# A recurrent mixer's second token half in reversed order, with one score product for both halves

## The diff under test

The tokens 128 to 255 are laid out in reversed order through the whole first mixer. In a reversed half the later block of a pair lies where the earlier one lies in the first half, so that at each level the 128 columns of a head that are keys (64 of each half) and the 128 that are queries (64 of each half) interleave without overlap: the weighed keys of both halves fill one tile `W[:, 0]`, the weighed queries `W[:, 1]`, and one product of 128 by 128 a head replaces two of 128 by 64. The masks take both diagonal quarters from that product. The running sums for the 256-token level are no longer scanned; they are added up from the 64-token sums at the seventh level. The fox heads' causal masks and sums are turned for the second half, and its outputs are turned back when they are copied to `YT`. The host turns the second half of the input.

```diff
+        def keys(x, B):
+            return runs(x, 0, [[512 + B, 2], [2 * B, 256 // B], [1, B]])
+        def queries(x, B):
+            return runs(x, B, [[512 - B, 2], [2 * B, 256 // B], [1, B]])
+        def borders(x, B):
+            return runs(x, B - 1, [[513, 2], [2 * B, 256 // B], [0, B]])
+        def weighed_keys(x, B):
+            return runs(x, 0, [[B, 2], [2 * B, 256 // B], [1, B]])
+        def weighed_queries(x, B):
+            return runs(x, 512 + B, [[-B, 2], [2 * B, 256 // B], [1, B]])
...
             def h_score(hf, lvl):                         # TensorE
-                A, B = (Kh, Qh) if lvl == 0 else (wbuf[(lvl - 1) % 2],) * 2
-                for t in range(2):
-                    out = take("h_score", hf, lvl, t)
...
-                            x = mm(out[:, h * 64:h * 64 + 64], w, later(m, lvl), True, True)
...
+                W = wbuf[(lvl - 1) % 2]
+                out = take("h_score", hf, lvl, 0)
+                L.wait_ge(S("g_hw"), 8 * hf + lvl)
+                L.wait_ge(S("v_hw"), 8 * hf + lvl)
+                for h in range(4):
+                    x = mm(out[:, h * 128:h * 128 + 128], W[:, 0, h, :], W[:, 1, h, :], True, True)
+                x.then_inc(S("p_hs"), 1)
...
             def f_out(h):                                 # ScalarE; VectorE alike
-                act(by_column(YT[:, h, 0, :]), by_row(banks[bank["f_out", h]][:, 0:256]), ACT.Copy).then_inc(S("a_fyh"), 1)
+                for t in range(2):
+                    x = act(by_column(YT[:, h, 0, :])[:, 2 * t:2 * t + 2, :], half_rows(banks[bank["f_out", h]][:, t * 128:t * 128 + 128], t), ACT.Copy)
+                x.then_inc(S("a_fyh"), 1)
...
-                L.e.tensor_tensor_scan(C64[:, h, :], m64, LG[:, h, :], 0.0, ALU.mult, ALU.add).then_inc(S("v_hc"), 1)
-                L.e.tensor_tensor_scan(C256[:, h, :], ones, LG[:, h, :], 0.0, ALU.mult, ALU.add).then_inc(S("v_hc"), 1)
+                for g in range(2):
+                    dst, src = [x[:, t, 2 * g:2 * g + 2, :].rearrange("p h n -> p (h n)") for x in (C64, LG)]
+                    if t:
+                        dst, src = dst[:, ::-1], src[:, ::-1]
+                    L.e.tensor_tensor_scan(dst, m64, src, 0.0, ALU.mult, ALU.add).then_inc(S("v_hc"), 1)
...
             def h_decay(hf, lvl):                         # VectorE
-                (Wv, Cv, _, _), ref = halves(lvl)
...
-                tt(Wv[:, :, 1, :], Cv[:, :, 1, :], ref, ALU.subtract).then_inc(S("v_hd"), 1)
+                W, B = wbuf[lvl % 2], SIZE[lvl]
...
+                if lvl == 6:
+                    L.wait_ge(S("g_hd"), 8 * hf + 6)
+                    tt(queries(C64, B), queries(C64, B), borders(C64, B), ALU.add).then_inc(S("v_hd"), 1)
...
+                tt(weighed_queries(W, B), queries(C64, B), borders(C64, B), ALU.subtract).then_inc(S("v_hd"), 1)
...
             def h_decay(hf, lvl):                         # GpSimd
-                L.e.tensor_tensor(Wv[:, :, 0, :], ref, Cv[:, :, 0, :], ALU.subtract).then_inc(S("g_hd"), 1)
+                    L.e.tensor_tensor(weighed_keys(W, B), borders(C64, B), keys(C64, B), ALU.subtract).then_inc(S("g_hd"), 1)
...
             def h_weigh(hf, lvl):                         # GpSimd; VectorE alike with queries
-                L.e.tensor_tensor(Wv[:, :, 0, :], Wv[:, :, 0, :], Kv[:, :, 0, :], ALU.mult).then_inc(S("g_hw"), 1)
+                dst, k = (weighed_keys(W, B), keys(Kh, B)) if lvl < 7 else (W[:, 0], Kh[:, 0])
+                L.e.tensor_tensor(dst, dst, k, ALU.mult).then_inc(S("g_hw"), 1)
```

More of the change, by code:

```diff
@@ L27 @@
 NBI = 5
-C_ID, C_CM, C_M64, C_ONE, C_TRI, C_WIN, C_END = 0, 128, 512, 768, 1024, 1280, 1360
+C_ID, C_CM, C_M64, C_CMR, C_TRR, C_TRI, C_WIN, C_END = 0, 128, 512, 768, 896, 1024, 1280, 1360
 P_MIX, P_FFN, P_PLE, P_NA, P_MLP, P_CB, P_CW, P_QG, P_KG, P_END = 0, 16, 32, 48, 64, 80, 168, 432, 433, 434
@@ L258, in stage @@
             hf, lvl = rest
-            for t in range(2):
-                take(("h_score", hf, lvl, t), ("v_hst", hf * 16 + 2 * lvl + t + 1))
+            for t in range(1 if lvl else 2):
+                take(("h_score", hf, lvl, t), ("v_hst", hf * 16 + 2 * lvl + (2 if lvl else t + 1)))
         elif name == "h_far":
@@ L356, in program @@
         ident = CST[:, C_ID:C_ID + 128]
-        ones = CST[:, C_ONE:C_ONE + 256]
+        ones = CST[:, C_TRI + 128:C_TRI + 256]
         tri = CST[:, C_TRI:C_TRI + 256]
@@ L369, in program @@
         TMP = [ar(17920, 2, 256), ar(18432, 2, 256)]
-        Fh, LG, Qh, Kh, C64, C256 = [ar(i * 1024, 4, T) for i in range(6)]
+        Fh, LG, Qh, Kh, C64, C256 = [ar(i * 1024, 2, 4, 128) for i in range(6)]
         GH, VH, ST = ar(6144, 2, 1024), ar(8192, 2, 1024), ar(10240, 4, 384)
@@ L403, in program, with runs @@
         wbuf = [Fh, LG]
[L405 to L414, removed]
+        def runs(x, off, dims):
+            return bass.AP(tensor=x.tensor, offset=x.offset + off, ap=[list(x.ap[0])] + dims)
+        def keys(x, B):
[8 more added lines that the diff above has]
+            return runs(x, 512 + B, [[-B, 2], [2 * B, 256 // B], [1, B]])
         def by_column(ap):
@@ L421, in by_row, with half_rows @@
             return ap.rearrange("p (r c) -> p r c", r=r) if len(ap.shape) == 2 else ap.rearrange("p k (r c) -> p k r c", r=r)
+        def half_rows(ap, t):
+            return by_row(ap, 2)[..., ::-1, ::-1] if t else by_row(ap, 2)
         def fox_small(h):
@@ L509, in sync_engine @@
             L = Lane(eng)
-            xv = a["x"].rearrange("(t p) d -> p t d", p=128)
+            xv = a["xr"].rearrange("(t p) d -> p t d", p=128)
             out = a["out"]
@@ L601, in h_score @@
             def h_score(hf, lvl):
-                A, B = (Kh, Qh) if lvl == 0 else (wbuf[(lvl - 1) % 2],) * 2
-                for t in range(2):
-                    out = take("h_score", hf, lvl, t)
[L605 to L615, removed]
-                            x = mm(out[:, h * 64:h * 64 + 64], w, later(m, lvl), True, True)
-                    x.then_inc(S("p_hs"), 1)
+                if lvl == 0:
+                    L.wait_ge(S("a_hk"), hf + 1)
+                    L.wait_ge(S("v_ws"), rooted_at(("hq", hf, 1)))
+                    for t in range(2):
+                        out = take("h_score", hf, lvl, t)
+                        for h in range(4):
+                            x = mm(out[:, h * 128:h * 128 + 128], Kh[:, t, h, :], Qh[:, t, h, :], True, True)
+                        x.then_inc(S("p_hs"), 1)
+                    return
+                W = wbuf[(lvl - 1) % 2]
+                out = take("h_score", hf, lvl, 0)
+                L.wait_ge(S("g_hw"), 8 * hf + lvl)
+                L.wait_ge(S("v_hw"), 8 * hf + lvl)
+                for h in range(4):
+                    x = mm(out[:, h * 128:h * 128 + 128], W[:, 0, h, :], W[:, 1, h, :], True, True)
+                x.then_inc(S("p_hs"), 1)
             def h_far(hf):
@@ L624, in h_far @@
                 for h in range(4):
-                    x = mm(out[:, h * 128:h * 128 + 128], W[:, h, 0:128], W[:, h, 128:256], True, True)
+                    x = mm(out[:, h * 128:h * 128 + 128], W[:, 0, h, :], W[:, 1, h, :], True, True)
                 x.then_inc(S("p_hs"), 1)
@@ L657, in f_sums @@
                 mm(out[0:8, 0:256], LS[:, 0, :], tri, True, False)
-                mm(out[0:8, 128:256], LS[:, 1, :], tri[:, 0:128], False, True).then_inc(S("p_cn"), 1)
+                mm(out[0:8, 128:256], LS[:, 1, :], CST[:, C_TRR:C_TRR + 128], False, True).then_inc(S("p_cn"), 1)
             def f_score(h):
@@ L707, in spread @@
                 for t in range(2):
-                    x = mm(out[:, t * 128:t * 128 + 128], ones[:, 0:128], (DG0, DG)[n][:, t, :], True, True)
+                    x = mm(out[:, t * 128:t * 128 + 128], ones, (DG0, DG)[n][:, t, :], True, True)
                 x.then_inc(S("p_rb"), 1)
@@ L905, in h_exp @@
                 L.wait_ge(S("g_hd"), 8 * hf + lvl + 1)
-                L.wait_ge(S("v_hd"), 8 * hf + lvl + 1)
-                act(W, W, ACT.Exp).then_inc(S("a_hx"), 1)
+                if lvl < 7:
+                    L.wait_ge(S("v_hd"), 8 * hf + lvl + (2 if lvl == 6 else 1))
+                    act(W, W, ACT.Exp).then_inc(S("a_hx"), 1)
+                    return
+                act(W[:, 0], W[:, 0], ACT.Exp)
+                L.wait_ge(S("v_hd"), 8 * hf + 7)
+                L.wait_ge(S("p_hs"), 10 * hf + 8)
+                act(W[:, 1], C64[:, 1], ACT.Exp).then_inc(S("a_hx"), 1)
             def h_far(hf):
-                L.wait_ge(S("p_hs"), 17 * hf + 17)
+                L.wait_ge(S("p_hs"), 10 * hf + 10)
                 L.wait_ge(S("g_st"), hf + 1)
@@ L929, in h_turn @@
                     c0 = 8 + 4 * hf
-                    act(by_column(YT[:, c0:c0 + 4, 0, :])[:, :, 2 * t:2 * t + 2, :], by_row(out, 2), ACT.Copy).then_inc(S("a_hyh"), 1)
+                    act(by_column(YT[:, c0:c0 + 4, 0, :])[:, :, 2 * t:2 * t + 2, :], half_rows(out, t), ACT.Copy).then_inc(S("a_hyh"), 1)
```

(93 more changed lines are left out.)

## The program it belongs to

```python
def hgrn2_recurrence(q, k, v, log_f):           # s = 256, h = 8, dk = dv = 128, CHUNK = 64
    ...
    def step(state, xs):
        qc, kc, vc, gc = xs
        cum = jnp.cumsum(gc, axis=2)
        o_inter = jnp.einsum('bhtk,bhkv->bhtv', qc * jnp.exp(cum), state)
        rel = jnp.where(tri[:, :, None], cum[:, :, :, None, :] - cum[:, :, None, :, :], -jnp.inf)
        scores = jnp.einsum('bhtk,bhsk,bhtsk->bhts', qc, kc, jnp.exp(rel))
        o_intra = jnp.einsum('bhts,bhsv->bhtv', scores, vc)
        last = cum[:, :, -1:, :]
        new_state = jnp.exp(last[:, :, 0, :])[..., None] * state + jnp.einsum('bhsk,bhsv->bhkv', kc * jnp.exp(last - cum), vc)
        return new_state, o_inter + o_intra
    ...
```

## The kernel as it stood

| | before |
|---|---|
| time, median of 3 runs | 2382.97 us (2382.7 to 2383.0) |
| profiled execution: time / span | 2383.15 us / 2381.3 us |
| TensorE matmul busy | 2370.4 us (100%), 12180 records |
| TensorE weight load busy | 2030.3 us (85%) |
| VectorE busy | 1530.6 us (64%), 1797 instructions |
| ScalarE busy | 1217.3 us (51%) |
| GpSimd busy | 214.7 us (9%), 316 instructions |
| granted TensorE clock | 1.000 |
| DMA | 458.18 MB, mean 192 GB/s |

### One profiled run, no edit

The page is one execution under the profiler, slowest core; times in us unless marked ns, Lnnn a source line. Parts: engine busy times, 40 slices in busy tenths (PEclk is TensorE's granted clock), DMA queues, the critical chain, the costliest instruction groups (busy, mean ns, idle before and its releaser), DMA issues.

```text
span 2381.3 us, 31260 instructions
## 1 busy us (share of the span) xinstructions
PE 2370.4 (100%) x12180; PEld 2030.3 (85%) x12180; DVE 1530.6 (64%) x1797; ACT 1217.3 (51%) x1585; POOL 214.7 (9%) x316
## 2 busy tenths in 40 slices
PE   8999999999999999999999999999999999999999
PEld 7998988788888888888877888888888888888887
DVE  6776865577567657767766676755654554555554
ACT  6555455565545545545565665655443443443442
POOL 0221410000000000000000444520000000000000
PEclk9999999999999999999999999999999999999999
DMA  9565886556656655655655767665566656566564
GB/s 309 153 167 174 170 203 208 177 168 192 209 177 192 202 185 186 203 178 185 221 187 165 214 198 219 198 211 183 183 195 193 191 188 194 188 192 194 185 205 149
DMA packets 333476, 458.18 MB, mean 192 GB/s; under 512 B 17664, under 2 KB 212608, under 8 KB 332688
## 3 DMA queue, kind: packets, MB, share of 16 engines
q1 hardware_dynamic: 324640, 440.52, 59.0%
q0 software_dynamic: 8544, 15.65, 3.5%
q10 hardware_dynamic: 144, 0.01, 0.0%
HBM read 446.54 MB, written 2.10 MB: 188 GB/s over the span
## 4 chain that ended last, share of the span: by engine, by line
PE 99%; DVE 0%; DMA 0%; ACT 0%; issue 0%; POOL 0%; SPq 0%; DVEq 0%
PE main L575 95%; PE aux L575 3%; PE aux L588 1%; DMA RAW<-in_w_in 0%; DVE AR L1180 0%; DVE LO L1177 0%; DVE XT L1180 0%; PE aux L673 0%; PE aux L649 0%; DVE AR L1177 0%; PE aux L598 0%; ACT AR L817 0%; ACT HI L817 0%; ACT XT L817 0%; POOL AR L1757 0%
## 5 line engine op out<-in xcount | busy, mean ns | idle before, releaser
L1177 DVE TENSOR_TENSOR LO<-RAW,HI 128x1024 fp32r<-128x1024 f32 (+2 forms) x833 | 1008.8, 1235 | 618.6 <-ACT HI L817 490.2
L817 ACT ACTIVATE HI<-RAW 128x1024 fp32r<-128x1024 f32 (+2 forms) x833 | 845.8, 1044 | 596.9 <-PE main L575 510.2
L575 PE MATMUL main<-XT,HI 128*128 128x512 f32 x2944 | 711.3, 392 | 0.0
L575 PE MATMUL main<-HI,YT 128*128 128x512 f32 x2240 | 693.3, 389 | 0.0
L575 PEld LDWEIGHTS main<-XT,HI 128*128 128x128 f32 x2944 | 539.3, 188 | 103.6 <-issue 0.2
L575 PEld LDWEIGHTS main<-HI,YT 128*128 128x128 f32 x2240 | 420.5, 188 | 87.0
L575 PE MATMUL main<-HI,XT 128*128 128x512 f32 (+1 forms) x1472 | 451.4, 384 | 6.7 <-DVE LO L1177 6.7
L575 PE MATMUL main<-LO,YT 128*128 128x512 f32 x1120 | 435.8, 389 | 0.0
L575 PEld LDWEIGHTS main<-XT,LO 128*128 128x128 f32 x2944 | 382.2, 191 | 17.3
L575 PE MATMUL main<-XT,LO 128*128 128x256 f32 x2944 | 387.6, 283 | 0.0
L575 PEld LDWEIGHTS main<-HI,XT 128*128 128x128 f32 x1472 | 275.0, 189 | 57.9 <-DVE XT L1180 7.0
(11 more groups left out here) (89 smaller groups left out, 738.7 us busy)
## 6 DMA issues: line engine op xcount, KB each, us to landing
RAW<-in_mlp_w SPq DMA_DIRECT2D x256, 512.0 KB, 4.3
RAW<-in_w_up SPq DMA_DIRECT2D x176, 512.0 KB, 4.8
RAW<-in_na_w_qkv SPq DMA_DIRECT2D x96, 512.0 KB, 5.2
RAW<-in_w_in SPq DMA_DIRECT2D x95, 512.0 KB, 4.6
RAW<-in_w_down SPq DMA_DIRECT2D x88, 512.0 KB, 4.6
RAW<-in_w_out SPq DMA_DIRECT2D x32, 512.0 KB, 4.5
RAW<-in_w_ple_gate SPq DMA_DIRECT2D x32, 512.0 KB, 4.5
RAW<-in_na_w_o SPq DMA_DIRECT2D x32, 512.0 KB, 4.5
```

Source lines behind the costliest of these rows:

```text
L575: return L.e.matmul(out, l, r, start=start, stop=stop, skip_group_check=True)
L817: return L.e.activation(out, x, f, **kw)
L1177: return L.e.tensor_tensor(out, x, y, op)
```

## A guess before measuring

The prediction took TensorE to bound the kernel, busy 2370.4 of 2381.3 us. Its saving of 11.8 us over 14 groups, checked by 10.9 us from busy time, led to 2371.4 us, range 2369.5 to 2374.5 us.

## On the chip

Faster: a run takes 0.52% less time than it did.

| | before | after |
|---|---|---|
| time, median | 2382.98 us (2382.7 to 2383.13, 4 runs) | 2370.52 us (2370.43 to 2370.56, 4 runs) |
| span of the profiled execution | 2381.3 us | 2368.7 us |
| TensorE matmul busy, records | 2370.4 us, 12180 | 2357.7 us, 12068 |
| VectorE busy | 1530.6 us | 1525.7 us |
| ScalarE busy | 1217.3 us | 1218.7 us |

The ratio is 0.9948, 95% interval [0.9936, 0.9959]: 12.46 us less. TensorE's busy time fell by 12.7 us and its records by 112; the granted clock is 1.0 in both profiles, so the clock has no part in it.

The account below looks back on a forecast made before the run.

Parts of the forecast that it names:

- the product shrinks to the price of the far product: TensorE's level score products: a group of 8 records costs 0.89 us in the chain, as the far product does, not 1.73 us.
- The term: Level score products on TensorE, 7 levels and 2 head groups: 14 x (1.73 - 0.89) = 11.8 us saved.
- The check by busy time: TensorE's score records: 224 old ones busy 26.5 us, 112 new at 0.139 us take 15.6 us, giving 10.9 us saved.
- the other engines stay off the path: VectorE loses half its scans, GpSimd and ScalarE do about the same work on other strides; no new wait expected.
- The room between the weighed keys and their product: GpSimd's keys, done at 109.31 us for the product at 112.66 us: 3.3 us, of which the shorter period takes 0.8.
- The rival outcome: New strides double GpSimd's two operations a level; 17 us lost against 11.8 saved gives 2388 us; chance of slower 0.03.
- half of the weight loads go, with as many columns streamed: A level's score product on TensorE: 16 records become 8, columns streamed stay the same, half of the weight loads go.

## Review

### Why the prediction was right, and what its sum left out

**The main cause.** The kernel gained 12.46 us because TensorE, which is on the chain for 99% of the span, has half of the weight loads in the 14 level products. Before, each product loaded 128 columns of weights and streamed 64 columns; the load set the pace. With only that undone (two products of 64 queries again, all the rest as changed) the kernel took 2383.04 us against 2382.88 us before and 2370.52 us changed: the whole gain hangs on it. With the products of 128 by 128 issued twice, so as many loads as before and twice the streamed columns, it took 2383.10 us: streaming 128 columns costs no more than streaming 64. With products of 64 keys by 64 queries, in an order that stays in one half of the keys, a record took 0.057 us in place of the 0.108 us with 128 keys: the same columns streamed, half the load, half the price. The runs change the load only by the width of the stationary tile, which also sets how many output partitions are written; those two aren't told apart.

**That the product shrinks to the price of the far product** was right. The far product, the last step of each head group, had the new shape in the kernel before already, and the prediction took 14 x (1.73 - 0.89) = 11.8 us from the two groups in that chain. After, each level stands at 0.89 us in the chain.

**The size was 0.9 us too small**: the forecast was 11.6 us less, and 12.46 us were measured (2370.52 us is inside the range, 2369.5 to 2374.5 us). The term compared a group that ends on 64 columns with one that ends on 128, and left out the stretch of the weight stream behind it, which went from 5.72 to 5.67 us: 14 x 0.05 = 0.7 us. That is a matter of where the chain draws its border: 16 records of 64 columns show as 1.73 + 5.72 us and 16 of 128 as 1.78 + 5.67 us, both 7.45 us. By whole periods, from one level's product to the next, it is 14 x (7.45 - 6.56) = 12.46 us. The other 0.2 us came from rounding between sum and forecast.

**The check by busy time was the worse measure.** It gave 10.9 us, from 0.139 us for an average record of 128 columns; the chain shows 0.89 / 8 = 0.111 us. Busy time counts a group's last record until it is through: a new group of 8 is busy for 1.05 us, from 104.99 us on, and moves the chain by 0.89 us.

**That the other engines stay off the path** was right, one reason aside. VectorE's 5 us of work saved brought nothing, and GpSimd's two operations kept their 2.03 and 1.67 us on the new strides. The room between the weighed keys and their product was to shrink by 0.8 us from 3.3 us; at that level it grew to 4.8 us, and only at later levels did it shrink, at the seventh from 6.7 to 5.8 us. The rival outcome, strides that double GpSimd's time and make it 2388 us, had no sign of it.

**That half of the weight loads go, with as many columns streamed,** was the prediction's account of the gain, and nothing in it tested that the loads set the pace; it took the price of the whole group from the far product, which holds whatever sets it. The runs bear the account out. The page "TensorE: Matmul & The Clock Gate" of the Trainium skill gives, in its section "LDWEIGHTS (loading the stationary operand)", a load's time as its columns divided by 1.2, in ns: 107 ns for 128. This case agrees: 0.108 us a record for the old groups in the chain. Its 53 ns for 64 columns agrees roughly with 0.057 us where the loads go to the same half of the outputs; the 0.035 us where the halves take turns is less, as two records run side by side there.

**What the account leaves out** is that the gain ends here. Records of 512 streamed fp32 columns took 3.43 / 8 = 0.429 us each, so 128 columns take an estimated 0.107 us, as long as the load of 128. By that estimate a further doubling of the streamed columns would double a record's time; no run tried it.

### What to carry to other kernels

Where TensorE is on the chain, look for products whose stationary tile is wide and whose moving tile is narrow, and price them by weight loads, not by columns streamed: packing two such products into one of twice the queries halved their cost here. That works until the streamed columns take as long as the load, here at about 128 fp32 columns for 128 columns of weights. Look for a group of the new shape already in the trace, and count whole periods, from one group's start to the next, since the border between two groups can hide some hundredths of a microsecond each. Work taken in the same change from engines with slack (5 us of VectorE here) was worth nothing by itself.

### What the runs showed of the hardware

- Sixteen fp32 records of 128 weight columns took the same time, 7.45 us from one level's product to the next, whether each streamed 64 or 128 columns. Eight that streamed 512 columns took 3.43 us, 0.429 us each; by that 128 columns take an estimated 0.107 us.
- Records with 64 weight columns run side by side when they go to different halves of the output partitions: with 128 streamed columns two started in the 0.11 us in which one of 128 weight columns starts, and 16 took 1.02 us a level in place of 1.78 us.
- So the order of loads matters: 32 records of 64 by 64 took 1.13 us a level when the half of the keys (and so of the output partitions) changed every four records, and 1.83 us when it changed once; 2377.36 against 2386.94 us for the kernel.
- Cutting the stationary tile into halves gained nothing over one product: the alternating halves took 1.02 us against 0.89 us, and the stretch of stream around them was 5.85 us in place of 5.67 us, with the weight loads idle for 0.22 us ahead of the group and 0.17 us behind it (2375.00 against 2370.52 us for the kernel).
